# The condition's product ahead of the biases, and a turned tile's scaled copies ahead of the next tile's norm

### Which function is being tuned?

```python
# first block (DEPTH = 2 layers)
silu_c = jax.nn.silu(c)
silu_cc = jax.nn.silu(c_ctx)[None]
for l in range(DEPTH):
    mod = silu_c @ w_ada[l] + b_ada[l]          # shifts, scales and gates
    ...

# second block
h = x
for l in range(DEPTH):
    lam_init = 0.8 - 0.6 * math.exp(-0.3 * l)
    hn = rms_norm_2(h, attn_norm_g[l])
    h = h + hybrid_mixer(hn, rope64, rope32, w_in[l], w_out[l], ...)
    h = h + memory_cross_attention(rms_norm_2(h, xattn_norm_g[l]), rms_norm_2(mem, mem_norm_g[l]),
                                   w_xq[l], w_xkv[l], w_xo[l])
return rms_norm_2(h, final_norm_g)
```

### What does the change do?

On TensorE the turn of the condition stays first; the turns of the biases move behind the first w_ada product, and the turns of the first tiles wait for the biases' columns. On VectorE the copies of those columns move into the mixer, behind the copy of the first product's row. In the second block, for layer 1 alone, both ScalarE and VectorE make their scaled copies of turned tile 0 (`gained`) before their part in tile 1's norm (`normed`).

```diff
--- before.py
+++ after.py
@@ -652,9 +652,11 @@
 
     @block.tensor
     def _(pe):
-        def turn_vectors():
+        def turn_condition():
             pe.wait_ge(*at("ld_vec1", 16 * VEC1_LOADS))
             pe.transpose(ps[1][:, 0:64], vec1[0:64, :], ident[0:64, 0:64]).then_inc(sem("vec_turned"), 1)
+
+        def turn_biases():
             pe.wait_ge(*at("ld_vec0", 16 * VEC0_LOADS))
             for i in range(2):
                 pe.transpose(ps[0][:, P + 24 * i:P + 24 * (i + 1)], PAIRED[:, i:2 * P:2], ident[0:24, 0:24])
@@ -823,8 +825,10 @@
             tokens = 4 * P if l == 0 else 2 * P
             if l == 0:
                 ada_product(0)
+                turn_biases()
                 ada_turn(0)
                 ada_product(2)
+                pe.wait_ge(*at("vec0t", 1))
                 for t in range(4):
                     for k in range(6):
                         first_turn(k, t)
@@ -1459,7 +1463,7 @@
             cross_out(1)
             last_release(pe)
 
-        turn_vectors()
+        turn_condition()
         for l in range(DEPTH):
             mixer(l)
             experts(l)
@@ -1825,8 +1829,8 @@
                 copied("G30", PROJ2[:, 0, 1152:1664])
             else:
                 normed("n3@1", 0, XN2, [read("X00", 0), read("X10", 0)])
+                gained("n3@1", 0, HT2, 24)
                 normed("n3@1", 1, XN2, [at("xo_rd@0", 2)])
-                gained("n3@1", 0, HT2, 24)
                 copied("G30", PROJ2[:, 0, 1152:1664])
             gained(f"n3@{l}", 1, HT2, 16 + 8 * l)
             got, done = filled("G40")
@@ -2003,6 +2007,18 @@
             bias = vec0t[:, 4 * s:4 * s + 4].unsqueeze(2).broadcast_to([P, 4, 2])
             dve.tensor_tensor(MODT[:, 0, 4 * s:4 * s + 4, :], got, bias, ALU.add).then_inc(sem("ada_done@0"), 1)
 
+        def bias_columns():
+
+            dve.wait_ge(*at("vec_turned", 2))
+            link(dve.tensor_copy(vec0t[:, :], ps[0][:, 0:P]))
+            pairs_in = ps[0][:, P:P + 48].rearrange("p (i l n q) -> p l n q i", i=2, l=DEPTH, n=3)
+            for l in range(DEPTH):
+                for n, c in enumerate((24, 32, 56)):
+                    ins = dve.tensor_copy(vec0t[:, 64 * l + c:64 * l + c + 8].rearrange("p (q i) -> p q i", i=2),
+                                          pairs_in[:, l, n])
+            link(ins)
+            dve.sem_inc(sem("vec0t"), 1)
+
         def rotate(v, cos, sin, h, w, temps):
 
             x0, x1 = v
@@ -2022,6 +2038,7 @@
             if l == 0:
                 n1_normed(0, 0)
                 ada_row(0)
+                bias_columns()
                 n1_normed(0, 1)
                 ada_column(0)
                 n1_normed(0, 2)
@@ -2558,9 +2575,12 @@
                     link(dve.tensor_tensor(y, y, q, ALU.mult))
                     dve.scalar_tensor_tensor(X[:, t, :], X[:, t, :], y, FG, ALU.mult, ALU.mult).then_inc(sem("x6"), 1)
                 normed("n3@0", 0, XN2)
-            normed(f"n3@{l}", 1, XN2)
-            for t in range(2):
-                gained(f"n3@{l}", t, HT2, 16 + 8 * l)
+                normed("n3@0", 1, XN2)
+                gained("n3@0", 0, HT2, 16)
+            else:
+                gained("n3@1", 0, HT2, 24)
+                normed("n3@1", 1, XN2)
+            gained(f"n3@{l}", 1, HT2, 16 + 8 * l)
             copied("G31", PROJ2[:, 1, 1152:1664])
             dve.wait_ge(*read("G30", l))
             dve.wait_ge(*read("G31", l))
@@ -2646,14 +2666,6 @@
         for s in range(2):
             ins = dve.tensor_tensor(CT[:, :, s], diag[:, 8 * s:8 * s + 8], vec1t[:, 8 * s:8 * s + 8], ALU.mult)
         ins.then_inc(sem("ct"), 1)
-        dve.wait_ge(*at("vec_turned", 2))
-        link(dve.tensor_copy(vec0t[:, :], ps[0][:, 0:P]))
-        pairs_in = ps[0][:, P:P + 48].rearrange("p (i l n q) -> p l n q i", i=2, l=DEPTH, n=3)
-        for l in range(DEPTH):
-            for n, c in enumerate((24, 32, 56)):
-                ins = dve.tensor_copy(vec0t[:, 64 * l + c:64 * l + c + 8].rearrange("p (q i) -> p q i", i=2),
-                                      pairs_in[:, l, n])
-        link(ins)
         for l in range(DEPTH):
             mixer(l)
             experts(l)
```

### What did one profiled run look like?

One profiled execution on the slowest core, in us unless ns is written; L12 is line 12 of the kernel. 1 busy time (PEld: TensorE's weight loads), 2 busy tenths in 40 slices (PEclk: granted clock), 3 DMA queues, 4 the chain that ended last, 5 costly groups with the idle time before them and its releaser, 6 DMA issues.

```text
span 2305.5 us, 31447 instructions
## 1 busy us (share of the span) xinstructions
PE 1977.2 (86%) x13540; PEld 1083.1 (47%) x13540; DVE 622.8 (27%) x1483; ACT 435.0 (19%) x1095; POOL 21.5 (1%) x42
## 2 busy tenths in 40 slices
PE   6999999998888989889999865667776599989997
PEld 4445554455434444335768531233432247564765
DVE  2022740234112222222361401201101235323532
ACT  2112721013110111012251110100000122222222
POOL 3000000000000000000000000000000000000000
PEclk9999999999999999999999888889988899999999
DMA  8554135217999999993314589999999833233320
GB/s 286 183 182 157 64 112 185 85 58 289 396 421 424 422 420 421 423 413 143 110 38 146 211 365 423 423 417 415 418 414 420 351 110 110 93 127 110 110 82 19
DMA packets 133831, 576.01 MB, mean 250 GB/s; under 512 B 7448, under 2 KB 16128, under 8 KB 92736
## 3 DMA queue, kind: packets, MB, share of 16 engines
q1 hardware_dynamic: 130752, 567.31, 62.1%
q0 software_dynamic: 2432, 6.52, 1.0%
q10 hardware_dynamic: 512, 0.19, 0.0%
HBM read 572.93 MB, written 1.05 MB: 249 GB/s over the span
## 4 chain that ended last, share of the span: by engine, by line
PE 53%; DMA 20%; issue 9%; PEld 8%; DVE 5%; ACT 2%; PEldq 2%; SPq 0%; ACTq 0%; DVEq 0%
DMA ring<-w_up_e 15%; PE ps L764 8%; PE ps L1123 6%; PE ps L1213 5%; PE ps L947 4%; PE ps L1221 3%; PEld ps L1157 3%; PE ps L780 2%; PE ps L1355 2%; PE ps L753 2%; PEldq L698 2%; DMA ring<-w_xkv 2%; PE ps L1157 2%; DMA ring<-w_down_e 1%; PE ps L1189 1%
## 5 line engine op out<-in xcount | busy, mean ns | idle before, releaser
L1123 PE MATMUL ps<-ring,reg_bc 128*32 128x512 f32 x3072 | 394.9, 651 | 147.4 <-DMA ring<-w_up_e 139.6
L1123 PEld LDWEIGHTS ps<-ring,reg_bc 128*32 128x32 f32 x3072 | 94.1, 114 | 425.5 <-DMA ring<-w_up_e 232.9
L764 PE MATMUL ps<-reg_a,ring 128*128 128x512 f32 (+1 forms) x768 | 253.9, 488 | 5.7 <-issue 4.4
L764 PEld LDWEIGHTS ps<-reg_a,ring 128*128 128x128 f32 x768 | 143.5, 190 | 104.8 <-issue 92.7
L2299 DVE TENSOR_TENSOR xall<-xall,ps 128x512 f32<-128x512 f32 x48 | 32.8, 686 | 448.1 <-PE ps L1095 448.1
L1213 PE MATMUL ps<-ring,reg_a 128*128 128x512 f32 (+2 forms) x448 | 147.4, 485 | 7.4 <-issue 5.9
L1720 ACT ACTIVATE reg_bc<-ps 128x512 f32<-128x512 f32 x48 | 28.7, 597 | 584.3 <-PE ps L1123 584.3
L2342 DVE TENSOR_TENSOR reg_a<-ps,reg_e 32x256 f32<-32x256 f32 x192 | 80.7, 420 | 196.3 <-PE ps L1157 193.9
L1157 PE MATMUL ps<-ring,reg_bc 128*32 128x256 f32 x2048 | 117.1, 380 | 15.7 <-issue 14.2
L753 PE MATMUL ps<-ring,reg_a 128*128 128x512 f32 (+1 forms) x288 | 112.8, 546 | 1.9 <-issue 1.5
L1213 PEld LDWEIGHTS ps<-ring,reg_a 128*128 128x128 f32 x448 | 75.7, 194 | 73.1 <-issue 70.0
(11 more groups left out here) (341 smaller groups left out, 2105.1 us busy)
## 6 DMA issues: line engine op xcount, KB each, us to landing
ring<-w_gate_e SPq DMA_DIRECT2D x128, 1024.0 KB, 11.3
ring<-w_up_e SPq DMA_DIRECT2D x128, 1024.0 KB, 14.1
ring<-w_down_e SPq DMA_DIRECT2D x64, 2048.0 KB, 15.1
ring<-w_in SPq DMA_DIRECT2D x34, 2048.0 KB, 8.2
ring<-w_ada SPq DMA_DIRECT2D x24, 2048.0 KB, 8.1
ring<-w_out SPq DMA_DIRECT2D x8, 2048.0 KB, 8.1
ring<-w_xkv SPq DMA_DIRECT2D x8, 1024.0 KB, 15.4
ring<-w_br_global SPq DMA_DIRECT2D x4, 1024.0 KB, 6.3
```

The source lines that it names most:

```text
L764: mm = pe.matmul(ps[j][:, 0:n], w[:, k, j * P:(j + 1) * P], HT[:, k, 0:n], start=(k == 0), stop=(k == KC - 1))
L1123: mm = pe.matmul(ps[s][32 * j:32 * j + 32, :], XGT[:, s, 2 * q + k, e * CAP:(e + 1) * CAP], w[:, j // 2, k, (j % 2) * COL:(j % 2 + 1) * CO ...
```

### What were the times without the change?

| | before |
|---|---|
| time, median of 3 runs | 2311.93 us (2310.72 to 2313.95) |
| the profiled execution's own time | 2307.34 us |
| its span | 2305.5 us |
| TensorE (PE) busy | 1977.2 us, 86% |
| VectorE (DVE) busy | 622.8 us, 27% |
| ScalarE (ACT) busy | 435.0 us, 19% |
| granted TensorE clock, mean | 0.964 |
| granted clock from 10 to 60 us | 1.00 |
| first turn of the biases starts (PE L660) | 16.36 us |
| VectorE copies the turned biases (DVE L2650, L2654) | 17.23 us on, 0.29 and 0.53 us |
| tile 3's first norm ends (DVE L1952) | 25.25 us |

### Faster or slower?

Change in run time: -0.2%.

The changed kernel takes 2307.38 us (median of 13 runs, 2304.01 to 2311.28), the kernel before 2311.93 us (median of 13, 2309.32 to 2315.17). The ratio is 0.998 with a 95% interval from 0.9972 to 0.9987: 4.55 us by the medians, 3.0 to 6.5 us by the interval (0.0013 and 0.0028 of 2311.93 us).

A forecast was written before the change was run, and what follows sets the result against it. The prediction took TensorE's waits for other engines' small work, not weights, as the bound, with VectorE the limit at the start. 1.3 us at the start plus 4.1 in the second block gave 5.4 us, so 2306.5 us, range 2304.0 to 2309.8.

The forecast's parts named there:

- its larger term, 4.1 us: Between the second block's layers: product starts 2.4 us earlier and runs 1.7 us faster, together 4.1 us.
- the start's term: At the kernel's start: the 24 turns end near 24.9 us instead of 26.3, about 1.3 us off the path.
- The outcome given the best chance: Whole kernel: faster by over 0.2%, chance 0.60; within 0.2% had 0.36, slower 0.04.
- The product was to start 2.4 us earlier: Second block, between layers: with scaled copies put ahead, the product starts near 67.1 us instead of 69.58, 2.4 us gained.
- TensorE's fast rate, 1.7 us: Second block, between layers: with a 1.3 us gap the 16 products take 7.11 us instead of 8.80, 1.7 us more.
- Tile 1's norm was to hide under the product: Second block, between layers: tile 1's norm ends near 69.9 us, hidden under the product that ends near 74.1.
- VectorE's norms as the limit: Start: bias columns move into VectorE's queue; its three remaining norms, about 1.4 us each, end at 24.3 us instead of 25.25.
- small work and not for weights: Both places: TensorE waits for other engines' small work; the first condition product's slab is there by about 12 us.
- the way to a slower kernel: Start: gap leaves TensorE slow, 3 to 4 us lost; second block's copies collide without gain; about 2315 us, slower 0.04.

### Why was the prediction right in its sum and wrong at the start?

**The main cause.** The kernel is faster because, between the second block's two layers, both halves of tile 0's scaled copies no longer stand behind tile 1's norm. There the product behind the turn of tile 0 starts 2.5 us earlier and, as TensorE no longer idles long ahead of it, runs 1.7 us faster: 4.2 us. The reordering there alone gave 2308.03 us against 2312.23 (ratio 0.9983, interval 0.9975 to 0.9992), the change at the start alone 2312.01 us (ratio 1.0004, interval 0.9995 to 1.0013). The whole change measured 0.998 (0.9972 to 0.9987), 2307.38 us, where 2306.5 was forecast (5.4 us less; 4.55 were measured). The sum came near because its larger term, 4.1 us, held; the start's term was forecast as a gain of 1.3 us and the rows show a loss of about 1 us, and the width of the range, 2304.0 to 2309.8, took that up. The outcome given the best chance, faster by over 0.2%, was just missed (4.55 of 2311.93 us is 0.197%).

**The forecast of 4.1 us in the second block** held in both of its terms. The product was to start 2.4 us earlier (its own numbers, 69.58 to 67.1, give 2.5); it starts 2.35 us behind the beginning of tile 0's turn instead of 4.86, 2.5 us earlier. It was to regain TensorE's fast rate, 1.7 us; it takes 7.11 us instead of 8.80. That the rate hangs on the idle time was shown by filling that time with useless turns and leaving the order alone: the product then also took 7.11 us, and the kernel 2310.27 us, 2.0 us less than before (interval 0 to 4.2). Tile 1's norm was to hide under the product, and ended 4.5 us before it was needed. The size of the rate's term is partly luck, as it differs between executions: without the reordering the same 16 instructions took 8.80, 8.53 and 10.15 us in three profiles, with it 7.10 and 7.11. Measured from tile 0's turn to the end of the span, the three took 240.8, 242.2 and 242.4 us (2305.5 less 2064.72, 2316.2 less 2074.03, 2312.1 less 2069.69), the two with it 236.9 and 236.9, and the one with the idle time filled 239.3. So this part saves 3.9 to 5.5 us, on the mean 4.9.

**The forecast of 1.3 us at the start** failed, and the step that failed is that TensorE would run its second condition product and the 24 turns at their old speed, with VectorE's norms as the limit. The prediction also had TensorE waiting at both places for small work and not for weights; at the start, with the biases out of the way, it waited for weights. The first product had to wait for its slab to 13.8 us (12 was expected), which did no harm: its row was copied at 18.35 us, right behind tile 0's norm, where 18.6 was forecast. The second waited for its own slab to 20.2 us, which is 1.4 us earlier than before.

Then the work was slower. With the biases moved, the second product took 3.64 us instead of 1.95 (1.69 more), the turns 3.63 instead of 2.84 (0.79 more), and the first product with w_in began 1.26 us later than before. The turns ended at 27.8 us, where 24.9 was forecast; VectorE's last norm ended at 23.77 us, earlier than the forecast 24.3, and was not the limit. With this part alone another execution lost 0.3 us: product 3.60, turns 2.81.

Before the change, waiting for the biases had put the first product, its turn and the second product close together, 17.1 to 23.5 us, and as I read it the slow rate was mostly used up on the first of them: in the three profiles with the old start the first took 3.64, 3.13 and 3.64 us and the second 1.95, 1.95 and 2.50. Moved forward, the first product stood alone with only some short turns behind it, and the second was slow as well. With useless turns in the idle pieces, the second product took 1.95 us again and the w_in product began at 27.12 us, 1.4 us earlier than with the start's part without them; the norms and the biases' copies were the same. Even there TensorE's own queue of turns set the pace, not VectorE's norms, whose last ended 1.4 us before the turns did. Two of the prediction's readings were a little off as well: ct, the first product's operand, was ready at 11.65 us, not 11.9, and the turns ended at 26.52 us before (23.68 + 2.84), not 26.3, so that 24.9 would have been a gain of 1.6 us and not of 1.3.

What the prediction named as the way to a slower kernel, a gap behind the first product that leaves TensorE slow for the second product and the turns, did happen at the start. It was priced at 3 to 4 us; it cost 2.5 (1.69 + 0.79) in the profile of the whole change and 1.6 in that of the start's part alone, where the turns were not slow, and the second product's start, 1.4 and 1.5 us earlier, gave part of it back.

**The clock.** Behind 3.77 us of idle time the granted clock, read in stretches of 4 us from the one in which the product began, was 0.57 of full speed and then 1.00 where the product took 8.80 and 8.53 us, and 0.50, the lower level of 1.2 GHz, and then 0.67 where it took 10.15. With the idle time filled, and with the copies put ahead, it was 1.00 throughout. The Trainium skill, "TensorE: Matmul & The Clock Gate", Part 1, says that the array's clock stands at 1.2 GHz by default and at 2.4 GHz once it has been busy. These rows agree. The same page of the Trainium skill says that how many products are slow varies from run to run of one kernel; the 8.53, 8.80 and 10.15 us above, of three kernels that have the same code there, agree.

**What stays open.** The start's cost is known from rows, not from the time: the w_in product began at 28.23, 27.22 and 28.45 us in three profiles with the old start and at 29.49 and 28.53 in two with the new one, so about 1 us later on the mean (29.0 against 28.0), though these are five executions whose own spread is as large. The difference is carried on for a while: in all six profiles the w_ada load near 133 us is issued 104.7 us behind the start of that product. At the next mark, the w_ada load near 430 us, other spreads have covered it (429.06, 430.67 and 429.65 us with the old start, 430.53 and 430.80 with the new one). The interval of that part's ratio spans from 1.2 us faster to 3.0 us slower. Nor is it known why the three profiles with the old start were also the three shortest, 587.5 to 590.9 against 591.7 to 593.2 us, in the unchanged stretch of the first block's experts. Whether the 1.1 us that the filled start shows against the profile before would reach the end was not resolved either (ratio 1.0003, interval 0.9994 to 1.0012). And the sum of the parts by rows, 4.9 less 1.0, is 3.9 us, which lies within the interval of 3.0 to 6.5 us around the measured 4.55. No run moved the copies of one engine alone. By the rows before, ScalarE's half ended at 2068.11 us and VectorE's at 2069.48, so ScalarE's alone should gain nothing and VectorE's alone, as an estimate, up to 1.4 us of the earlier start.

### What carries over to other kernels?

When a product waits for the halves of a turned tile on two engines, write those copies into each queue before any work that only the next tile needs; here that was, by the rows, worth 2.5 us for the earlier start and 1.4 to 3.0 us more because TensorE's idle time no longer made the product behind it slow. Price a piece of TensorE work by what the engine did just before it, not by how long the same piece took in its old place: pulling a small product forward, away from its neighbours, left the next one slow. And ask when the weights land before moving a product ahead of everything else.

### What did the runs show of the hardware?

- One profile's number for the slow rate is not enough: the same 16 instructions behind the same 3.77 us of idle time took 8.53, 8.80 and 10.15 us, against 7.1 at full speed, and the first condition product 3.64, 3.64 and 3.13 us with the same start.
- The granted clock in the profile's early stretches can't be relied on: it reads 1.00 from 17 to 20 us of the kernel before, where 64 instructions took 3.64 us, though 64 of the same kind took 1.95 us later; the durations tell it. In the start's part alone the second product's stretch did show 0.57.
- A stretch of unchanged code in which weights stream almost without a pause took 587.5 to 593.2 us in six profiles, a difference larger than the whole gain; even the three profiles with the same old start there differ by 3.4 us. The one pair of profiles alone would have told the wrong sign (spans of 2305.5 before and 2309.5 after).
